# Eight column tiles of X scaled by VectorE and turned plainly, layer-norm sums added up before TensorE

### Which function is being tuned?

```
for l in range(2):
    shift, scale, gate = split(silu(c) @ ada_w[l] + ada_b[l])
    h = rms_norm(x, norm_g[l]) * (1.0 + scale) + shift
    z = h @ w_in[l]
    ...
    u = causal_depthwise_conv(u, dw_w[l], dw_b[l])
    u = silu(layer_norm(u, conv_ln_g[l], conv_ln_b[l]))
    u = u @ w_pw[l] + b_pw[l]
    ...
    x = x + gate * (concat(mla_out, conv_out) @ w_out[l])
```

### Which lines change?

Column tiles 8 to 15 of X are no longer turned by the diagonal: VectorE multiplies them by the row scale into a new buffer XS (`x_scale`), and TensorE transposes two column tiles of both row tiles into one bank (`pair_turn`), which is evicted, split and stored for both row tiles together (`h_pair`). The task lists are set accordingly. In the layer norm VectorE adds the partial sums down to one 256-wide operand before TensorE sums over partitions, for the mean and for the variance, and the centring stands first in its step. In the attention of the first block two matmuls with the same stationary operand become one of 256 columns.

```diff
+        XS = put("XS", [128, 2, 1024], off=oS)
...
             after[b - 1] += [("x_end", g, 0), ("x_end_square", g, 0), ("rms_end", g, 0), ("h_diag", l, 0), ("high", b + 2), ("x_end", g, 1)]
-            after[b - 1] += [("h_turn", l, 0, q) for q in range(3)]
+            after[b - 1] += [("h_turn", l, 0, 0), ("h_turn", l, 0, 1), ("x_scale", l, 0, 2)]
             after[b - 1] += [("h_begin", l, 0, 0), ("h_first", l, 0, 0), ("x_end_square", g, 1), ("rms_end", g, 1),
-                             ("h_begin", l, 0, 1), ("h_diag", l, 1), ("h_first", l, 0, 1), ("h_shift", l, 0, 1), ("h_begin", l, 1, 0), ("h_first", l, 1, 0),
+                             ("h_begin", l, 0, 1), ("h_diag", l, 1), ("h_first", l, 0, 1), ("x_scale", l, 1, 2), ("h_shift", l, 0, 1), ("h_begin", l, 1, 0), ("h_first", l, 1, 0),
                              ("h_begin", l, 1, 1), ("h_first", l, 1, 1), ("h_split", l, 0, 1), ("h_shift", l, 1, 1)]
-            after[b] += [("h_split", l, 1, 1)]
-            after[b + 1] += [("h_shift", l, 0, 2), ("h_split", l, 0, 2), ("h_turn", l, 0, 3)]
-            after[b + 2] += [("h_turn", l, 1, 2), ("h_shift", l, 0, 3), ("h_split", l, 1, 2)]
-            after[b + 3] += [("h_split", l, 0, 3), ("h_turn", l, 1, 3), ("h_split", l, 1, 3)]
+            after[b] += [("h_split", l, 1, 1), ("pair_turn", l, 4)]
+            after[b + 1] += [("x_scale", l, 0, 3), ("x_scale", l, 1, 3), ("pair_turn", l, 5), ("h_pair", l, 4)]
+            after[b + 2] += [("pair_turn", l, 6), ("h_pair", l, 5)]
+            after[b + 3] += [("pair_turn", l, 7), ("h_pair", l, 6)]
+            after[b + 4] += [("h_pair", l, 7)]
...
             after[s + 2].append(("ln_mean", l))
-            after[s + 2].append(("ln_centre", l))
+            after[s + 2].insert(0, ("ln_centre", l))
+            after[s + 3].append(("ln_pairs", l))
             after[s + 5].append(("ln_var", l))
             after[s + 5].insert(0, ("ln_rstd", l))
...
-        on_vector = lambda t, q: q == 0 or q > 1 and t == 1
-        buffer = lambda t, q: t if q == 0 else (2 + t if q == 1 else (q % 2 if t else q))
+        buffer = lambda t, q: 2 * q + t
...
-                    e.matmul(o[:, 0:128], v0, TA[:, h, 0:128], start=True, stop=True)
-                    e.matmul(o[:, 128:256], v0, TA[:, h, 128:256], start=True, stop=False)
-                    m = e.matmul(o[:, 128:256], v1, TA[:, h, 256:384], start=False, stop=True)
+                    e.matmul(o, v0, TA[:, h, 0:256], start=True, stop=False, skip_group_check=True)
+                    m = e.matmul(o[:, 128:256], v1, TA[:, h, 256:384], start=False, stop=True, skip_group_check=True)
...
+            def pair_turn(l, i):
+                pb = bank(("h", l, i))
+                for t in range(2):
+                    e.wait_ge(*x_scaled.at(l, t, i // 2))
+                turn(pb, XS, 0, 2 * i - 8)
+                turn(pb, XS, 1, 2 * i - 7).then_inc(*T.filled(("h", l, i)))
...
             def ln_mean(l):
                 pb = bank(("lnm", l))
-                for part in range(2):
-                    e.wait_ge(*ln_d.at(l, "sum", part))
-                for i, x in enumerate((FB[:, 2, 0:256], FB[:, 3, 0:256], FB[:, 3, 256:512])):
-                    m = e.matmul(pb[:, 0:256], ONE, x, start=i == 0, stop=i == 2)
-                m.then_inc(*T.filled(("lnm", l)))
+                e.wait_ge(*ln_d.at(l, "sum", 3))
+                e.matmul(pb[:, 0:256], ONE, FB[:, 2, 0:256], start=True, stop=True).then_inc(*T.filled(("lnm", l)))
 
             def ln_var(l):
                 pb = bank(("lnv", l))
                 e.wait_ge(*ln_d.at(l, "squares"))
-                for part in range(2):
-                    for t in range(2):
-                        m = e.matmul(pb[:, t:t + 1], SQL[:, 0, part * 256 + t * 128:part * 256 + (t + 1) * 128], ONE[:, 0:1],
-                                     start=part == 0 and t == 0, stop=part == 1 and t == 1, skip_group_check=True)
+                for t in range(2):
+                    m = e.matmul(pb[:, t:t + 1], SQL[:, 0, t * 128:(t + 1) * 128], ONE[:, 0:1], start=t == 0, stop=t == 1, skip_group_check=True)
                 m.then_inc(*T.filled(("lnv", l)))
...
-                    e.wait_ge(*h_low.at(l, t, kt // 4, kt // 2 % 2 if kt < 4 else 0))
+                    e.wait_ge(*(h_low.at(l, "pair", kt // 2) if kt > 7 else h_low.at(l, t, kt // 4, kt // 2 % 2 if kt < 4 else 0)))
...
             def h_shift(l, t, q):
                 name = ("h", l, t, q)
                 e.wait_ge(*T.ready(name))
-                if q > 1:
-                    e.wait_ge(*h_low.at(l, q - 2, 1, 0))
                 for j in range(4):
                     kt = 4 * q + j
                     m = e.activation(FB[:, buffer(t, q), j * 128:(j + 1) * 128], T.ap(name)[:, j * 128:(j + 1) * 128], ACT.Identity,
...
             def h_split(l, t, q):
                 e.wait_ge(*T.emptied(("h", l, t, q)))
                 h_high_half(l, t, 4 * q, 4, (l, t, q, 0))
+
+            def h_pair(l, i):
+                name, f = ("h", l, i), FB[:, i - 4, :]
+                if i % 2 == 0:
+                    e.wait_ge(*T.ready(name))
+                    e.wait_ge(*(h_low.at(l, 0, 0, 1) if i == 4 else h_low.at(l, 0, 1, 0)))
+                    for k in range(2):
+                        m = e.activation(f[:, 256 * k:256 * k + 256], T.ap(name)[:, 256 * k:256 * k + 256], ACT.Identity,
+                                         scale=SCL[:, 2 * i + k:2 * i + k + 1], bias=MOD[:, l, 2 * i + k:2 * i + k + 1])
+                    m.then_inc(*T.drained(name))
+                e.wait_ge(*T.emptied(name))
+                e.activation(flat(AH[:, 2 * i:2 * i + 2, :]), f, ACT.Copy).then_inc(*h_high.up(l, "pair", i))
...
-                name, f = ("h", l, t, q), FB[:, buffer(t, q), :]
-                if on_vector(t, q):
-                    e.wait_ge(*T.ready(name))
-                    for j in range(4):
-                        m = h_scale(l, f, 4 * q + j, name, j)
-                    m.then_inc(*T.drained(name))
+                f = FB[:, buffer(t, q), :]
                 e.wait_ge(*h_high.at(l, t, q, 0))
                 h_lower(t, f, 4 * q, 0, 4).then_inc(*h_low.up(l, t, q, 0))
+
+            def x_scale(l, t, c):
+                e.wait_ge(*rstd.at(("ob", 0) if l else ("m2", 7), t))
+                e.tensor_scalar(XS[:, t, 512 * c - 1024:512 * c - 512], X[:, t, 512 * c:512 * c + 512], ST[:, 74 + t:75 + t], None, ALU.mult).then_inc(*x_scaled.up(l, t, c))
+
+            def h_pair(l, i):
+                name, f = ("h", l, i), FB[:, i - 4, :]
+                if i % 2:
+                    e.wait_ge(*T.ready(name))
+                    e.wait_ge(*(h_high.at(l, 1, 0, 1) if i == 5 else h_high.at(l, 1, 1, 0)))
+                    for k in range(2):
+                        m = e.tensor_scalar(f[:, 256 * k:256 * k + 256], T.ap(name)[:, 256 * k:256 * k + 256], SCL[:, 2 * i + k:2 * i + k + 1], MOD[:, l, 2 * i + k:2 * i + k + 1], ALU.mult, ALU.add)
+                    m.then_inc(*T.drained(name))
+                e.wait_ge(*h_high.at(l, "pair", i))
+                low(flat(AL[:, 2 * i:2 * i + 2, :]), f, flat(AH[:, 2 * i:2 * i + 2, :])).then_inc(*h_low.up(l, "pair", i))
...
                     e.tensor_tensor(FB[:, 3, :], flat(CA[:, 4:6, :]), flat(CA[:, 6:8, :]), ALU.add).then_inc(*ln_d.up(l, "sum", 1))
+                    e.wait_ge(*ln_d.at(l, "sum", 0))
+                    e.wait_ge(*ln_d.at(l, "sum", 1))
+                    e.tensor_tensor(FB[:, 2, 0:256], FB[:, 2, 0:256], FB[:, 3, 0:256], ALU.add).then_inc(*ln_d.up(l, "sum", 2))
+                    e.wait_ge(*ln_d.at(l, "sum", 2))
+                    e.tensor_tensor(FB[:, 2, 0:256], FB[:, 2, 0:256], FB[:, 3, 256:512], ALU.add).then_inc(*ln_d.up(l, "sum", 3))
...
+            def ln_pairs(l):
                 for i in range(2):
                     e.wait_ge(*ln_a.at(l, 2 * i + 1))
                     e.tensor_tensor(SQL[:, 2 * i, :], SQL[:, 2 * i, :], SQL[:, 2 * i + 1, :], ALU.add).then_inc(*ln_d.up(l, "pair", i))
                 e.wait_ge(*ln_d.at(l, "pair", 1))
-                e.tensor_tensor(SQL[:, 0, :], SQL[:, 0, :], SQL[:, 2, :], ALU.add).then_inc(*ln_d.up(l, "squares"))
+                e.tensor_tensor(SQL[:, 0, :], SQL[:, 0, :], SQL[:, 2, :], ALU.add).then_inc(*ln_d.up(l, "quarter"))
+                e.wait_ge(*ln_d.at(l, "quarter"))
+                e.tensor_tensor(SQL[:, 0, 0:256], SQL[:, 0, 0:256], SQL[:, 0, 256:512], ALU.add).then_inc(*ln_d.up(l, "squares"))
```

More of the change, by code:

```diff
@@ L458, in build @@
         k_sq, k_ms, k_rs, k_nrm, k_rope = tally("k_squares"), tally("k_mean"), tally("k_rstd"), tally("k_scale"), tally("k_rope")
-        rope_zero = tally("rope_rows_cleared")
+        rope_zero, x_scaled = tally("rope_rows_cleared"), tally("x_scaled")
         mx, ex, rcp, o_high = tally("score_max"), tally("score_exp"), tally("score_recip"), tally("o_high")
@@ L465, in build @@
```

(10 more changed lines are left out.)

### What did one profiled run look like?

The page is one execution under the profiler, slowest core; times in us unless marked ns, Lnnn a source line. Parts: engine busy times, 40 slices in busy tenths (PEclk is TensorE's granted clock), DMA queues, the critical chain, the costliest instruction groups (busy, mean ns, idle before and its releaser), DMA issues.

```text
span 1912.0 us, 25289 instructions
## 1 busy us (share of the span) xinstructions
PE 1905.1 (100%) x9406; PEld 1609.9 (84%) x9406; DVE 1559.7 (82%) x2134; ACT 1026.6 (54%) x1506; POOL 136.8 (7%) x88
## 2 busy tenths in 40 slices
PE   9999999999999999999999999999999999999999
PEld 7888888888888888888888888888888888888887
DVE  6898888778878888888877568888897688888986
ACT  5656556455444444444445454567656555667562
POOL 1241233000000000000000000001100000010000
PEclk9999999999999999999999999999999999999999
DMA  7787877889898888888897546655556466555554
GB/s 260 250 282 245 292 253 244 272 276 316 285 300 292 291 300 286 301 295 297 289 305 249 181 155 188 192 164 166 160 188 198 145 193 176 173 168 160 198 188 143
DMA packets 259181, 445.22 MB, mean 233 GB/s; under 512 B 15883, under 2 KB 123421, under 8 KB 258803
## 3 DMA queue, kind: packets, MB, share of 16 engines
q1 hardware_dynamic: 258643, 443.42, 71.3%
q10 hardware_dynamic: 416, 0.19, 0.0%
HBM read 441.39 MB, written 2.16 MB: 232 GB/s over the span
## 4 chain that ended last, share of the span: by engine, by line
PE 99%; DVE 0%; DMA 0%; ACT 0%; issue 0%; SPq 0%; POOL 0%; DVEq 0%; ACTq 0%
PE P L741 72%; PE P L799 13%; PE P L800 6%; PE P L501 2%; PE P L595 1%; PE P L634 1%; PE P L633 1%; PE P L619 0%; PE P L561 0%; DMA RAW<-in_sb_w_qkv_dram 0%; PE P L541 0%; PE P L540 0%; PE P L641 0%; PE P L586 0%; PE P L651 0%; PE P L587 0%
## 5 line engine op out<-in xcount | busy, mean ns | idle before, releaser
L1218 DVE TENSOR_TENSOR WL<-RAW,WH 128x1024 fp32r<-128x1024 f32 (+1 forms) x649 | 790.6, 1224 | 235.3 <-ACT WH L1187 232.7
L1187 ACT ACTIVATE WH<-RAW 128x1024 fp32r<-128x1024 f32 (+1 forms) x647 | 669.9, 1046 | 521.5 <-PE P L741 250.9
L741 PE MATMUL P<-WH,AHL 128*128 128x512 f32 (+1 forms) x2048 | 642.3, 389 | 0.5 <-ACT WH L1187 0.2
L741 PEld LDWEIGHTS P<-WH,AHL 128*128 128x128 f32 x2048 | 382.2, 188 | 76.5 <-issue 1.4
L741 PE MATMUL P<-WL,AHL 128*128 128x512 f32 (+1 forms) x1024 | 392.1, 385 | 0.0
L799 PE MATMUL P<-AHL,WH 128*128 128x512 f32 x1024 | 359.9, 398 | 0.0
L741 PE MATMUL P<-WH,BH 128*128 128x512 f32 x896 | 351.5, 392 | 0.0
L741 PE MATMUL P<-WH,BL 128*128 128x512 f32 x896 | 349.0, 390 | 0.0
L741 PE MATMUL P<-WL,BH 128*128 128x512 f32 x896 | 348.7, 389 | 0.0
L800 PE MATMUL P<-AHL,WL 128*128 128x256 f32 x1024 | 282.3, 281 | 0.0
L1215 DVE SCALAR_TENSOR_TENSOR ADA<-RAW,CC,ADA 128x1024 f32<-128x1024 f32 x180 | 238.0, 1322 | 0.0
(11 more groups left out here) (270 smaller groups left out, 1453.3 us busy)
## 6 DMA issues: line engine op xcount, KB each, us to landing
RAW<-in_ada_w_dram SPq DMA_DIRECT2D x192, 512.0 KB, 5.1
RAW<-in_mlp_w_in_dram SPq DMA_DIRECT2D x128, 512.0 KB, 4.8
RAW<-in_mlp_w_out_dram SPq DMA_DIRECT2D x128, 512.0 KB, 5.2
RAW<-in_sb_w_qkv_dram SPq DMA_DIRECT2D x95, 512.0 KB, 5.0
RAW<-in_w_in_dram SPq DMA_DIRECT2D x80, 512.0 KB, 4.2
RAW<-in_w_in_dram SPq DMA_DIRECT2D x128, 256.0 KB, 3.1
RAW<-in_w_out_dram SPq DMA_DIRECT2D x64, 512.0 KB, 4.4
RAW<-in_sb_w_o_dram SPq DMA_DIRECT2D x32, 512.0 KB, 5.3
```

The source lines that it names most:

```text
L741: return e.matmul(P[:, 2 * u.pair + t, 0:u.w], x, w, start=u.first and k == 0 and part == 0, stop=u.last and k == u.nk - 1 and part == 2)
L1187: e.activation(WH[:, n % NH, 0:size], RAW[:, i % NR, 0:size], ACT.Copy).then_inc(w_high, 1)
L1218: return e.tensor_tensor(o, x, h.bitcast(F32), ALU.subtract)
```

### How fast was the old version?

| | |
|---|---|
| median of 3 runs | 1913.39 us (1913.26 to 1913.95) |
| the profiled execution | 1913.83 us, span 1912.0 us |
| TensorE busy | 1905.1 us, 100% of the span |
| VectorE busy | 1559.7 us, 82% |
| ScalarE busy | 1026.6 us, 54% |
| DMA | 233 GB/s on average |
| chain that ended last | TensorE 99% |
| granted TensorE clock | 1.0 of full speed |

### Faster or slower?

The kernel needs nearly the same time, 0.19% less.

The kernel takes 1910.12 us in the median of 18 runs, the kernel before 1913.63 us in as many. The ratio is 0.9981 with a 95% interval of 0.9974 to 0.9988, so the change made the kernel faster by 0.19%, 3.5 us. The profiled execution has a span of 1908.6 us, against 1912.0 us before, at a granted clock of 1.00 in both. One run of the kernel after took 2089.04 us at a granted clock of 0.851 and one of the kernel before 3883.35 us; the medians are hardly moved by them.

What follows compares the result with a forecast made beforehand. TensorE, busy for 1905 of 1912 us, was taken to bound the kernel. Turns and stalls +4.8, layer norm -2.0 and attention -0.3 gave +2.5 us: 1915.8 us, 8 times in 10 between 1910.5 and 1917.8.

Steps and rivals of the forecast that it cites:

- The stall of 3 us per layer: Pair turn behind the fourth piece of weights: TensorE waits about 3.1 us per layer for X tiles VectorE scales late.
- The way named for the other side: VectorE reaches the second scalings before TensorE asks, giving 1909.4 us; chance of faster by over 0.2%: 0.09.
- Half the price for each turn: Making h, per layer: four diagonal turns of 0.89 us go, four pair turns of 0.44 us come.
- The third turn as free filler: Start of each layer: the third diagonal turn only filled a wait for VectorE, so its 0.89 us becomes waiting.
- The scaling ahead of the first evictions in layer 1: Start of layer 1: VectorE's new scaling lands before the first evictions, costing about 0.4 us more.
- The layer norm: Per layer, mean sums -0.86 us, variance -0.4 us, longer additions perhaps +0.3 us; -2.0 us in all.
- sixteen times 0.01 us: Attention: each merged matmul takes 0.43 us against 0.44 us for the two it replaces, -0.3 us in all.

### Why was the prediction wrong?

**The cause of what was measured.** The kernel is 3.5 us faster (1910.12 against 1913.63 us) since TensorE, which is never idle for long, has fewer records to get through: plain transposes of scaled tiles instead of matmuls by a diagonal gave 2.0 us (put into the kernel before alone: 1911.55 against 1913.59 us), the added-up layer-norm sums 1.8 us (alone: 1911.83 against 1913.59 us). The merged attention matmul gave 0.2 us, which can't be told from none. The three add up to 4.0 us, 0.5 us too much. Of this 0.3 us is counted twice: twelve products at the start of layer 1 took 3.09 us in the kernel before and 2.77 us with either of the first two parts alone. The other 0.2 us is within the spread of such medians.

**The stall of 3 us per layer: this step failed.** The prediction took it that the second pair turn of each layer waits for X tiles which VectorE scales only behind a weight split that ends at 1138.73 us. That is a misreading of the diff. The turn waits for the scaling numbered `i // 2`, which is 2 for both i = 4 and i = 5: tiles 8 to 11, scaled by 1130.81 us, long before TensorE asks at 1136.66 us. Only the third and fourth pair turns read tiles 12 to 15. Those are ready at 1139.60 us and the third turn starts at 1139.87 us, a margin of at most 0.27 us. It takes 0.50 us instead of 0.44, which may be a last bit of waiting: in the kernel with a later turn made twice it started farther behind the scaling, at 1140.24 us, and took 0.44 us. The time of VectorE's scaling had been estimated well (near 1139.6 us), so what failed is who reads it. A kernel in which the second pair turn was made to wait for those tiles stood for 3.1 us in each layer, as long as forecast, and took 1918.18 us. That is 8.1 us more than the kernel after and not 6.2 us, since TensorE's clock fell to half for a while behind the stalls, a cost for which the sum had no term. The 6.2 us of stall in the sum turned a gain of 3.7 us into a loss of 2.5 us. The way named for the other side, with this stall missing, gave 1909.4 us, 0.7 us from what was measured, but for another reason: it had VectorE scale the last tiles before TensorE asks, and VectorE scaled them no earlier.

**Half the price for each turn: right.** The prediction gave a plain pair turn half the records and half the time of a diagonal turn. Four tile turns by the diagonal take 0.89 us, eight records, four plain transposes 0.44 us, four records, in the chain before and after. The Trainium skill, "Perfetto Trace Analysis", section "Transposes", asks for transposes to be issued as transposes and not as standard matmuls. The trace agrees with that advice, by these two numbers.

**The third turn as free filler: right.** The prediction took it that the third diagonal turn of a layer had only filled a wait, so that its going gains nothing. In the kernel before TensorE made three turns before its first product, in 2.92 us, while VectorE needed until 1128.43 us for that product's rows. With two turns left, the first product started 3.03 us after the first turn, where it was 3.02 us, and the list of waits has a new entry of 1.2 us at most, twice. Eight more records per layer put back there cost nothing (1909.86 us against 1910.12), and the same eight records two turns later cost 1.6 to 1.8 us (1911.92 us).

**The scaling ahead of the first evictions in layer 1: right in kind, too large.** In layer 1 the first of the new scalings stands on the way to the first product. It was put at 0.4 us. From the start of the diagonal's making to the first product it was 3.45 us before (1516.56 to 1520.01) and 3.70 us after (1514.95 to 1518.65), so 0.25 us.

**A wait that the prediction missed.** In the kernel before, two products of the seventh unit of each layer took 0.82 us where their neighbours took 0.62, at 1150.02 and 1541.78 us: VectorE wrote the last low halves of h only from 1149.60 to 1150.29 us. After the change this is gone in both layers, 0.2 us each. The timeline of TensorE in the kernel before (start us, us, engine, line, operation, out and in):

```profile
1149.34 0.62 PE L741 MATMUL P<-WH,AHL 128*128 128x512 f32 x2
...
1150.02 0.82 PE L741 MATMUL P<-WH,AHL 128*128 128x512 f32 x2
```

Between the two products of the second line TensorE stood for 0.2 us; by the times it was until row tile 1 was there. For layer 0 the whole sum is then -4 x 0.89 + 4 x 0.44 + 0.89 - 0.2 + 0.06 = -1.05 us, and the turn of the first gated values came 1.0 us earlier against the start of the layer. In layer 1 the same stretch, from the diagonal's making on, was 1.07 us shorter (54.95 against 56.02 us): the 0.25 us more are made up by the 0.3 us of the twelve products above, another wait that the prediction had not seen.

**The layer norm: near in size, partly by luck.** -2.0 us was forecast, -1.8 us measured alone, but the layer norms themselves gave only 0.65 us each, 1.3 us in all; the rest was the 0.3 us at the start of layer 1 and the spread. The mean gave 0.84 us per layer as forecast (0.86). The variance gave 0.21 us instead of 0.4, as four records after a wait took 0.58 us and not half of 0.79; and the wait for the longer chain of additions was 0.4 us, where 0.3 had been allowed.

**Slips in the sum, too small to matter.** -0.86 -0.4 +0.3 twice is -1.9 us and not -2.0; sixteen times 0.01 us is 0.2 us and not 0.3 (the chain has 0.24); 1913.39 + 2.5 is 1915.9 us and not 1915.8; and without the stall the terms give 1909.7 us and not 1909.4.

### What carries over to other kernels?

Where one engine is busy all the time, work taken from it is worth its full pitch only where it stands on the chain; the same eight records per layer were worth nothing or 1.6 to 1.8 us by their place. Before a stall goes into a forecast, write down for each consumer which index of the producer's counter it waits for: one division by two decided the sign here. And where a kernel's margin is as thin as the 0.27 us between the last scaling and its first reader, note it, since a longer delay of VectorE would make TensorE wait there.

### What did the runs show of the hardware?

A stall of TensorE cost more than its length. In the kernel whose second pair turn was made to wait for tiles 12 to 15, TensorE stood for 3.1 us in layer 0 (1136.7 to 1139.8 us) and went on at a granted clock of 0.50, its 1.2 GHz level; it was back at 2.4 GHz before 1144.7 us. Twelve products took 3.88 us there instead of 2.77. After the second stall the clock was 1.00 for about a microsecond of work and then fell too; its twelve products took 4.33 us instead of 2.75. Nine runs of that kernel lay between 1916.3 and 1923.0 us, at mean clocks of 1.000 down to 0.996, while the eleven runs of each other experiment agreed within 1.6 us. The two quickest, at a clock of 1.000, were 6.2 and 6.5 us over the kernel after, which is little more than the two stalls alone, so the clock fell there not at all, or only briefly; these runs have no trace. The waits of up to 1.2 us at the start of each layer left it alone: in the kernel after it was 1.00 in these stretches, here around the one in layer 0 (stretch us, its length, busy PE, PEld, DVE, ACT and POOL with counts, granted clock, DMA share, GB/s):

```profile
1126.50:1128.60 2.10, 1.15 (x11) 0.95 (x9) 1.35 (x4) 0.97 (x3) 0.00 (x0) 1.00 0.04 14
1128.60:1130.60 2.00, 1.95 (x11) 1.71 (x12) 1.71 (x6) 1.12 (x5) 0.56 (x1) 1.00 0.00 0
```

The Trainium skill, "TensorE: Matmul & The Clock Gate", section "What's actually happening", says that a gate sets this clock by how busy the engine has been of late, to one of these two levels. The trace agrees as to the two levels, 1.00 before the first stall and 0.50 after it.
